# Second layer's keys and values: two column tiles advance together per input tile, and VectorE alternates between two elementwise steps

## The chip, the cores and the metric

The kernel runs on one core of a Trainium2 chip. The metric is the device time in microseconds of one execution, as the median of several runs. A core has five engines that run their own instruction queues and meet on semaphores: TensorE (PE, matrix products), VectorE (DVE), ScalarE (ACT), GpSimd (POOL) and SyncE (SP, here only a queue for DMA transfers).

## The reference

Two transformer-like layers follow each other on 512 latent tokens of width 2048 (plus 256 context tokens in the first). What the change touches is the seam between them: the first layer's output projection and norm, and the second layer's modulation and its projection to keys and values.

```python
    # end of the first layer
    x = x + gate[:, None] * (jnp.concatenate([ya, yb], axis=-1) @ w_out[layer])
    return rmsnorm(x, final_norm_g)
    # start of the second layer
    shift, scale, gate = jnp.split(mod, 3, axis=-1)
    h = x * (1.0 + scale) + shift
    proj = h @ w_in[l]
    q, k, v, g_attn, glu_a, glu_b, g_conv = jnp.split(proj, SPLIT_POINTS, axis=-1)
```

Keys and values together are 512 columns of `proj`.

## The kernel before

All arrays lie transposed: a tile is 128 channels (partitions) by 512 tokens, and `X`, `whole`, `high` and `low` hold 16 of them. The program is a chain of phases, each a block in which every engine has its own instruction list; a phase begins when all engines have ended the one before. The change is in `phase_out`.

**Products in three parts.** A float32 product is made of three matmuls in a rounded format: each operand is split into a rounded part (`high`, `w_high`) and the remainder (`low`, `w_low`), and `column_tile` adds high x high, low x high and high x low into one PSUM bank. One column tile (128 output columns) takes its weights as two halves of 8 input tiles each, so it has 2 x 8 x 3 = 48 matmuls. `parts` holds exactly two split halves.

**Who splits the weights.** Raw halves come by DMA through a ring of four slots (`stream`, on SP's queue). POOL's `split_weights` goes through the halves in order: it waits for the slot (`w_loaded`) and for `S[done]` to show that the half two places earlier has been used, writes the rounded part (L1019) and the remainder (L1021), and counts up `w_used`. PE waits in `column_tile` for `w_used` before each half and counts up `S[done]` at its last matmul of that half.

**The order in `phase_out`.** PE first makes the 16 column tiles of the output projection (halves 0 to 31), then, behind the root of the norm (`o_rt`), four column tiles of keys and values into four PSUM banks (halves 32 to 39), in the order column 0 first half, column 0 second half, column 1 first half, and so on. For the input of these four:

- DVE computes the reciprocal of the root (L2598), then for all 16 tiles `X[:, k]` times the norm's weight and the reciprocal (L2601, "scaling"; both tensor operands lie in SBUF), and after all of them, for all 16 tiles, `low = whole - high` (L2604, "low part"), each behind `o_hh`.
- ACT computes for each tile `whole`, the modulated tile, behind the scaling (`o_n`, L2553), and one tile later `high`, the rounded tile (L2556), which counts up `o_hh`.
- PE's column 0 waits for each tile's low part (`o_hl`); the other three columns find them all there.

L2595 (DVE), ahead of this, adds a finished output column from its PSUM bank to `X`. In later phases L3034 is a convolution step on DVE with its tensors in SBUF, L2822 a matmul of another product.

Of the kernel before, what the change touches and what calls it, by code (L numbers as in the profile page):

```python
# [16 lines left out]
F32 = mybir.dt.float32  # L17
F32R = mybir.dt.float32r
ALU = mybir.AluOpType
# [3 lines left out]
P = 128  # L23
D = 2048
KT = D // P
# [12 lines left out]
HK = KT // 2  # L38
# [20 lines left out]
def loads(half):  # L59

    return (half - RING) // RING * 16
# [2408 lines left out]
def phase_out(nc, e):  # L2470


    io, carve, S, pj, gate, mod2, pr, ones = (e[k] for k in ("io", "carve", "S", "pj", "gate", "mod2", "pr", "ones"))
    ydram, w_used, bias_rows, cst, C = e["ydram"], e["w_used"], e["bias_rows"], e["cst"], e["C"]
    xdram, x_saved, unused = e["xdram"], e["x_saved"], e["unused"]
    high, low = e["high"], e["low"]
    X = carve(KT, LAT)
    whole = carve(KT, LAT)
    sq = carve(2, LAT)
    rstd = carve(LAT)  # L2480
# [4 lines left out]
    half = io["base_o"]  # L2485
    banks = [pj[0][:, 0:LAT], e["xu"][0][:, 0:LAT]]
    kv_banks = banks + [e["xu"][1][:, 0:LAT], pj[2][:, 0:LAT]]
    ring, w_loaded = e["ring"], e["w_loaded"]

    with nc.Block() as block:  # L2490
        @block.gpsimd
        def _(pool):

            pool.memset(unused[:, 0:1], 0.0).then_inc(S["o_r"], 2)
            pool.memset(unused[:, 1:2], 0.0).then_inc(S["o_done"], DONE)
            split_weights(pool, e, "o_done", loads(half), 0, 2 * KT + 8)

        @block.sync
        def _(sp):
            def weights(src, at, s):  # L2500

                sp.wait_ge(w_used, at - RING + s + 1)
                sp.dma_start(ring[:, s], src[s // 2, :, s % 2 * HK:s % 2 * HK + HK]).then_inc(w_loaded[s], 16)

            weights(io["w_out"], half, 0)
            for q in range(8):
                sp.dma_start(whole[:, 2 * q:2 * q + 2], ydram[2 * q:2 * q + 2].rearrange("k p t -> p k t")).then_inc(S[f"o_y{q}"], 16)
                if q == 1:
                    weights(io["w_out"], half, 1)
            weights(io["w_out"], half, 2)  # L2510
            weights(io["w_out"], half, 3)
            sp.dma_start(X[:, 0:4], io["xT"][:, 0:4]).then_inc(S["o_x"], 16)
            sp.dma_start(X[:, 4:KT], io["xT"][:, 4:KT]).then_inc(S["o_xx"], 16)
            stream(sp, e, io["w_out"], half, KT, 1)
            stream(sp, e, io["w_kv"], half + 2 * KT, 4)
            for s in range(RING):
                weights(io["w_2"], half + 2 * KT + 8, s)

        @block.scalar
        def _(act):  # L2520
            act.dma_start(win[0:32], io["win"]).then_inc(S["o_w"], 16)
            for k in range(KT):
                act.wait_ge(S[f"o_y{k // 2}"], 16)
                act.activation(high[:, k], whole[:, k], ACT.Copy).then_inc(S["o_yh"], 1)

            act.wait_ge(S["o_b"], 1)
            act.dma_start(bias_rows, rel[0:16]).then_inc(S["o_bd"], 16)
            copies = bass.AP(tensor=e["bias_copies_t"], offset=0, ap=[[P * 384, 16], [384, P], [1, 384]])
            rows = bass.AP(tensor=bias_rows.tensor, offset=0, ap=[[384, 16], [0, P], [1, 384]])
            skew = bass.AP(tensor=e["bias_copies_t"], offset=127, ap=[[383, P], [P * 384, 16], [1, 256]])  # L2530

            def squares(i):
                for t in range(2):
                    act.wait_ge(S["o_r"], 2 + i * 2 + t + 1)
                    act.wait_ge(S["o_ss"], i * 2 + 1)
                    act.activation(sq[:, t], X[:, bass.ds(i * 2 + t, 1)].rearrange("p a t -> p (a t)"), ACT.Square).then_inc(S["o_sq"], 1)

            squares(0)
            act.wait_ge(S["o_bd"], 16)
            act.dma_start(copies, rows).then_inc(S["o_bd"], 16)  # L2540
            squares(1)
            act.wait_ge(S["o_bd"], 32)
            act.dma_start(e["bias"][:], skew).then_inc(S["o_bd"], 16)
            with act.Fori(2, KT // 2) as i:
                squares(i)
            act.wait_ge(S["o_bd"], 48)
            act.wait_ge(S["o_ss"], KT + 1)
            act.wait_ge(S["o_v"], 1)
            act.activation(rstd[:], pj[2][:, 0:LAT], ACT.Sqrt, bias=eps[:], scale=1.0 / D).then_inc(S["o_rt"], 1)
            act.wait_ge(S["o_done"], DONE + 2 * KT)  # L2550
            for k in range(KT):
                act.wait_ge(S["o_n"], k + 1)
                act.activation(whole[:, k], X[:, k], ACT.Identity, bias=mod2[:, k:k + 1], scale=scl[:, k:k + 1]).then_inc(S["o_h"], 1)  # L2553
                if k:
                    act.wait_ge(S["o_h"], k)
                    act.activation(high[:, k - 1], whole[:, k - 1], ACT.Copy).then_inc(S["o_hh"], 1)  # L2556
            act.wait_ge(S["o_h"], KT)
            act.activation(high[:, KT - 1], whole[:, KT - 1], ACT.Copy).then_inc(S["o_hh"], 1)
            act.dma_start(xdram.rearrange("k p t -> p k t"), X[:]).then_inc(x_saved, 16)

        @block.tensor
        def _(pe):
            pe.wait_ge(S["o_w"], 16)
            pe.matmul(pj[1][0:16, 0:384], pr("rel", 16)[0:32], win[0:32, 0:384], start=True, stop=True).then_inc(S["o_bm"], 1)
            pe.wait_ge(S["o_v"], 2)
            pe.matmul(pj[2][:, 0:LAT], ones, sq[:, 0], start=True, stop=True).then_inc(S["o_ss"], 1)
            for i in range(KT // 2):
                for t in range(2):
                    pe.wait_ge(S["o_r"], 1 + i * 2 + t)
                    column_tile(pe, e, "o_done", banks[t], half + i * 4 + 2 * t + 1, None if i or t else "o_yl")  # L2570
                for t in range(2):
                    pe.wait_ge(S["o_sq"], i * 2 + t + 1)
                    pe.matmul(pj[2][:, 0:LAT], ones, sq[:, t], start=False, stop=True,
                              skip_group_check=True).then_inc(S["o_ss"], 1)
            pe.wait_ge(S["o_rt"], 1)
            for j in range(4):
                column_tile(pe, e, "o_done", kv_banks[j], half + 2 * KT + 2 * j + 1, None if j else "o_hl")

        @block.vector
        def _(dve):  # L2580
            dve.memset(eps[:], 1e-6).then_inc(S["o_v"], 1)
            dve.memset(sq[:, 0], 0.0).then_inc(S["o_v"], 1)
            for k in range(KT):
                dve.wait_ge(S["o_yh"], k + 1)
                dve.tensor_tensor(low[:, k], whole[:, k], high[:, k].bitcast(F32), ALU.subtract).then_inc(S["o_yl"], 1)
            dve.wait_ge(S["o_bm"], 1)
            dve.tensor_tensor(rel[0:16], pj[1][0:16, 0:384], win[0:16, 384:768], ALU.add).then_inc(S["o_b"], 1)
            dve.wait_ge(S["o_x"], 16)
            for i in range(KT // 2):
                if i == 2:  # L2590
                    dve.wait_ge(S["o_xx"], 16)
                for t in range(2):
                    dve.wait_ge(S["o_done"], DONE + i * RING + 2 * t + 2)
                    x, g = X[:, i * 2 + t], gate[:, i * 2 + t:i * 2 + t + 1]
                    dve.scalar_tensor_tensor(x, banks[t], g, x, ALU.mult, ALU.add).then_inc(S["o_r"], 1)  # L2595
            dve.tensor_scalar(scl[:], mod2[:, KT:2 * KT], 1.0, None, ALU.add).then_inc(S["o_v"], 1)
            dve.wait_ge(S["o_rt"], 1)
            dve.reciprocal(rstd[:], rstd[:]).then_inc(S["o_v"], 1)  # L2598
            dve.wait_ge(S["o_v"], 4)
            for k in range(KT):  # L2600
                dve.scalar_tensor_tensor(X[:, k], X[:, k], pr("fng", KT)[:, k:k + 1], rstd[:], ALU.mult, ALU.mult).then_inc(S["o_n"], 1)  # L2601
            for k in range(KT):
                dve.wait_ge(S["o_hh"], k + 1)
                dve.tensor_tensor(low[:, k], whole[:, k], high[:, k].bitcast(F32), ALU.subtract).then_inc(S["o_hl"], 1)  # L2604
            dve.wait_ge(S["o_hl"], KT)


# [680 lines left out]
def extra(a, arr, pack, tiles, cols):  # L3288
# [3 lines left out]
    w = a["w_in_2"]  # L3292
    q, kv, ga, ua, ub, gc = (w[:, a0:a1] for a0, a1 in ((0, 1024), (1024, 1536), (1536, 2560), (2560, 3584), (3584, 4608), (4608, 5632)))
    arr["w_kv"] = tiles(kv)
    two = lambda v: v.reshape(D, 4, 2, P)
    q, ga, ua, ub = two(q), two(ga), two(ua), two(ub)
    arr["w_2"] = tiles(np.stack([q[:, :, 0], q[:, :, 1], ua[:, :, 0], ub[:, :, 0], ua[:, :, 1], ub[:, :, 1], ga[:, :, 0], ga[:, :, 1]], 2)
# [45 lines left out]
```

## Time and profile before

| | us |
|---|---|
| three runs, median (lowest to highest) | 3698.22 (3694.42 to 3699.43) |
| the profiled execution, its own time | 3692.63 |
| its span | 3690.8 |
| PE busy, matmuls | 3144.2 (85%) |
| DVE busy | 1990.8 (54%) |
| ACT busy | 1033.9 (28%) |
| POOL busy | 736.6 (20%) |
| mean granted PE clock | 0.924 |

The span runs from the first to the last instruction of one profiled execution; the rest of its own time lies around it. Busy times are sums over stages with different limits, so the share of one engine says little about one stage: the stage of the change lies at about 2784 to 2847 us of the span. Matmuls are pipelined: a matmul's duration in a row includes time in which the next one runs already, so PE's pace is read from the distance of starts.

### The profile page before, as it was taken

Reading aid. Unit: us, or ns where it says so; the run is one execution under the profiler, and the core shown is the slowest. Engines: PE = TensorE matmul, PEld = TensorE weight load, DVE = VectorE, ACT = ScalarE, POOL = GpSimd, SP = SyncE. Lnnn points to the kernel's source line nnn. Section 1 sums busy time; section 2 is a strip of 40 time slices with the busy share of each in tenths; the row PEclk is TensorE's granted clock in tenths of the full one; section 3 lists DMA queues with packets and bytes.
Section 4 is the critical chain, followed back from the end, with each engine's and each line's share of the span. In section 5 each row is a group of like instructions: output and inputs, shape, how many; then the busy total and the mean of one; then the engine's idle time right before and its main releaser. Section 6 shows DMA issues by size and latency. Waiting matters only on the chain. (4 is left out here: it accounts for less than half of the span.)

```text
span 3690.8 us, 68228 instructions
## 1 busy us (share of the span) xinstructions
PE 3144.2 (85%) x28936; PEld 2597.5 (70%) x28936; DVE 1990.8 (54%) x3438; ACT 1033.9 (28%) x1649; POOL 736.6 (20%) x581
## 2 busy tenths in 40 slices
PE   8769999998999947666776778997997999998897
PEld 1158888886888846666666668886775777886484
DVE  2543555564555435555555656885103489887223
ACT  1313555453433311111111112322103433422202
POOL 0000000000000002122221200000664344465183
PEclk9879999998999978788887889998998999999998
DMA  9122434435454534444454534332623222221321
GB/s 393 58 67 66 150 119 142 134 116 166 150 185 157 157 120 152 133 152 144 131 155 139 165 95 150 118 93 75 217 86 120 75 80 82 79 85 64 113 95 72
DMA packets 263469, 465.88 MB, mean 126 GB/s; under 512 B 110480, under 2 KB 157040, under 8 KB 256800
## 3 DMA queue, kind: packets, MB, share of 16 engines
q1 hardware_dynamic: 217280, 365.12, 30.5%
q0 software_dynamic: 24336, 83.08, 6.9%
q10 hardware_dynamic: 21584, 13.77, 1.3%
q8 instruction: 208, 3.41, 0.4%
q14 instruction: 61, 0.50, 0.0%
HBM read 382.86 MB, written 81.63 MB: 126 GB/s over the span
## 5 line engine op out<-in xcount | busy, mean ns | idle before, releaser
L1038 PE MATMUL pjl<-high,w_high 128*128 128x512 f32 x816 | 328.3, 402 | 25.1 <-DVE low L2604 16.6
L1039 PE MATMUL pjl<-low,w_high 128*128 128x512 f32 x816 | 320.7, 393 | 0.0
L1040 PE MATMUL pjl<-high,w_low 128*128 128x512 f32 x816 | 320.3, 393 | 0.0
L2028 POOL DMA_DIRECT2D arena_r<-in_w_ada x256 | 138.7, 542 | 673.8 <-DVE arena_r L2398 617.2
L3034 DVE SCALAR_TENSOR_TENSOR arena<-arena,par 128x512 f32<-128x512 f32 x232 | 266.2, 1148 | 6.8
L1170 DVE TENSOR_TENSOR wl_in<-ring,wh_in 128x1024 fp32r<-128x1024 f32 x136 | 164.3, 1221 | 133.1 <-ACT wh_in L1163 133.1
L1021 POOL TENSOR_TENSOR w_low<-ring_o,w_high 128x1024 fp32r<-128x1024 f32 x88 | 221.8, 2520 | 6.9
L1151 PE MATMUL pjl<-h_high,wh_in 128*128 128x512 f32 x544 | 214.8, 395 | 9.2 <-DVE wl_in L1170 9.2
L2674 POOL TENSOR_TENSOR w_low<-ring_o,w_high 128x1024 fp32r<-128x1024 f32 x64 | 169.6, 2651 | 253.7 <-ACT w_high L2863 253.0
L2018 POOL MEMSET unused<- 128x1 f32 x2 | 0.1, 100 | 1102.7 <-POOLq L196 1102.7
L1151 PE MATMUL xu<-h_high,wh_in 128*128 128x512 f32 x544 | 220.2, 405 | 0.0
L1019 POOL TENSOR_TENSOR w_high<-ring_o,cst 128x1024 fp32r<-128x1024 f32 x88 | 172.2, 1956 | 235.9 <-PE pjl L1040 87.1
L1151 PE MATMUL xu<-h_high,wl_in 128*128 128x512 f32 x544 | 215.1, 395 | 0.0
L2122 PE MATMUL tp<-cst,arena_r 64*64 64x64 f32 x2304 | 96.4, 250 | 139.0 <-DVE arena_r L2353 137.2
L1151 PE MATMUL pjl<-h_high,wl_in 128*128 128x512 f32 x544 | 214.5, 394 | 0.0
L1151 PE MATMUL xu<-h_low,wh_in 128*128 128x512 f32 x544 | 213.9, 393 | 0.0
L1151 PE MATMUL pjl<-h_low,wh_in 128*128 128x512 f32 x544 | 213.5, 393 | 0.0
L2398 DVE SCALAR_TENSOR_TENSOR arena_r<-arena_r,csk 128x512 f32<-128x512 f32 x240 | 179.2, 747 | 61.0 <-DMA arena_r<-in_w_ada 53.4
L1038 PEld LDWEIGHTS pjl<-high,w_high 128*128 128x128 f32 x816 | 154.9, 190 | 70.2 <-issue 25.9
L2122 PEld LDWEIGHTS tp<-cst,arena_r 64*64 64x64 f32 x2304 | 90.9, 164 | 141.4 <-issue 141.4
L1040 PEld LDWEIGHTS pjl<-high,w_low 128*128 128x128 f32 x816 | 154.9, 190 | 33.4
L1039 PEld LDWEIGHTS pjl<-low,w_high 128*128 128x128 f32 x816 | 155.0, 190 | 32.5 <-issue 1.7
(469 smaller groups left out, 7359.0 us busy)
## 6 DMA issues: line engine op xcount, KB each, us to landing
ring<-in_w_lr SPq DMA_DIRECT2D x136, 512.0 KB, 4.1
arena_r<-in_w_ada POOLq DMA_DIRECT2D x256, 256.0 KB, 3.7
arena<-in_w_ada SPq DMA_DIRECT2D x32, 1024.0 KB, 11.7
ring_o<-in_w_out SPq DMA_DIRECT2D x64, 512.0 KB, 3.6
ring_o<-in_w SPq DMA_DIRECT2D x64, 512.0 KB, 3.5
arena_r<-rk_d SPq DMA_DIRECT2D x47, 384.0 KB, 4.5
rk_d<-arena_p SPq DMA_DIRECT2D x72, 192.0 KB, 1.9
arena_p<-gate_rows SPq DMA_DIRECT2D x32, 386.0 KB, 6.2
```

The lines of the kernel that those rows point to most:

```text
L1019: pool.tensor_tensor(h, w, one, ALU.mult).then_inc(S[done + "h"], 1)
L1021: pool.tensor_tensor(l, w, h.bitcast(F32), ALU.subtract).then_inc(w_used, 1)
L1038: pe.matmul(lat, wh[:, c], ah, start=kk == 0, stop=False)
L1039: pe.matmul(lat, wh[:, c], al, start=False, stop=False)
L1040: last = pe.matmul(lat, wl[:, c], ah, start=False, stop=kk == KT - 1)
L1151: last = pe.matmul(lat, w[:, s, k], a[:, kk, 0:LAT], start=first, stop=final)
L1170: dve.tensor_tensor(e["wl"][:, n % RING], e["ring2"][:, n % 2], e["wh"][:, n % RING].bitcast(F32), ALU.subtract).then_inc(S["p_split"], 1)
L2028: pool.dma_start(late[:, x % LATE], io["w_ada"][8 + x // 16, :, x % 16]).then_inc(S[f"r_lw{x % LATE}"], 16)
L2122: last = [pe.matmul(o[hs, d, u], T[hs, d, u] if l else TT[a % 2][hs, d, u], istk[hs], start=True, stop=True) for hs in HEADS]
L2398: dve.scalar_tensor_tensor(a, late[:, k % LATE], c, a, ALU.mult, ALU.add).then_inc(S["r_lu"], 1)
L2674: pool.tensor_tensor(e["parts"][1][:, s % 2], ring[:, s].rearrange("p k c -> p (k c)"), e["parts"][0][:, s % 2].bitcast(F32), ALU.subtract ...
L3034: link(dve.scalar_tensor_tensor(ca[:], x[:, o:o + LAT], w[:, o:o + 1], ca[:], ALU.mult, ALU.add))
```

## The change

PE makes columns 0 and 1 of the keys and values together: for each input tile, behind its low part, three matmuls for column 0 and three for column 1. It does so over the first halves of both columns, then over the second halves; ahead of each of the two stretches it waits until both halves of the pair are split. Columns 2 and 3 stay as they are, without the waits per tile. DVE runs one loop in which scaling k is followed by low part k-2. On the host, `w_kv` is stored with the second half of column 0 and the first half of column 1 exchanged, so that the stream brings the halves in the new order of use.

```diff
             pe.wait_ge(S["o_rt"], 1)
-            for j in range(4):
-                column_tile(pe, e, "o_done", kv_banks[j], half + 2 * KT + 2 * j + 1, None if j else "o_hl")
+            w_high, w_low = e["parts"]
+            for hf in range(2):
+                pe.wait_ge(w_used, half + 2 * KT + 2 * hf + 2)
+                for k in range(HK):
+                    kk, c = hf * HK + k, slice(k * P, k * P + P)
+                    pe.wait_ge(S["o_hl"], kk + 1)
+                    for j in range(2):
+                        pe.matmul(kv_banks[j], w_high[:, j, c], high[:, kk], start=kk == 0, stop=False)
+                        pe.matmul(kv_banks[j], w_high[:, j, c], low[:, kk], start=False, stop=False)
+                        last = pe.matmul(kv_banks[j], w_low[:, j, c], high[:, kk], start=False, stop=kk == KT - 1)
+                        if k == HK - 1:
+                            last.then_inc(S["o_done"], 1)
+            for j in range(2, 4):
+                column_tile(pe, e, "o_done", kv_banks[j], half + 2 * KT + 2 * j + 1)
...
-            for k in range(KT):
-                dve.scalar_tensor_tensor(X[:, k], X[:, k], pr("fng", KT)[:, k:k + 1], rstd[:], ALU.mult, ALU.mult).then_inc(S["o_n"], 1)
-            for k in range(KT):
-                dve.wait_ge(S["o_hh"], k + 1)
-                dve.tensor_tensor(low[:, k], whole[:, k], high[:, k].bitcast(F32), ALU.subtract).then_inc(S["o_hl"], 1)
+            for k in range(KT + 2):
+                if k < KT:
+                    dve.scalar_tensor_tensor(X[:, k], X[:, k], pr("fng", KT)[:, k:k + 1], rstd[:], ALU.mult, ALU.mult).then_inc(S["o_n"], 1)
+                if k >= 2:
+                    dve.wait_ge(S["o_hh"], k - 1)
+                    dve.tensor_tensor(low[:, k - 2], whole[:, k - 2], high[:, k - 2].bitcast(F32), ALU.subtract).then_inc(S["o_hl"], 1)
...
     arr["w_kv"] = tiles(kv)
+    kv = arr["w_kv"].copy()
+    arr["w_kv"][0, :, HK:KT], arr["w_kv"][1, :, 0:HK] = kv[1, :, 0:HK], kv[0, :, HK:KT]
```

## Rows read from the trace of the kernel before

**Rows 1.** Costliest groups of the page: busy us, mean ns | idle before, its releaser
```profile
L1038 PE MATMUL pjl<-high,w_high 128*128 128x512 f32 x816 | 328.3, 402 | 25.1 <-DVE low L2604 16.6
```

**Rows 2.** Waits from 2782 to 2848: who waited for whom, us in total, times, longest
```profile
PE pjl L1038 <- DVE low L2604: 16.6, 2, 15.6
```

**Rows 3.** Timeline of DVE: start us, us, line, operation, count [idle before]
```profile
2781.41 0.75 DVE L2595 SCALAR_TENSOR_TENSOR arena<-xu,gate,arena 128x512 f32<-128x512 f32 x1 [10.13 <-PE xu L1040]
...
2788.29 10.69 DVE L2601 SCALAR_TENSOR_TENSOR arena<-arena,par 128x512 f32<-128x512 f32 x16
2798.90 7.90 DVE L2604 TENSOR_TENSOR low<-arena,high 128x512 fp32r<-128x512 f32 x13
...
2808.37 4.56 DVE L2604 TENSOR_TENSOR low<-arena,high 128x512 fp32r<-128x512 f32 x2 [0.54 <-ACT high L2556]
```

**Rows 4.** Timeline of ACT, the first modulated and rounded tiles
```profile
2789.14 1.52 ACT L2553 ACTIVATE arena<-arena,mod 128x512 f32<-128x512 f32 x2 [4.27 <-DVE arena L2601]
2790.56 0.61 ACT L2556 ACTIVATE high<-arena 128x512 fp32r<-128x512 f32 x1
2791.08 0.80 ACT L2553 ACTIVATE arena<-arena,mod 128x512 f32<-128x512 f32 x1
```

**Rows 5.** Timeline of PE, matmuls 1 to 3, 24, 45, 46 and 192 of keys and values
```profile
2799.73 0.76 PE L1038 MATMUL pjl<-high,w_high 128*128 128x512 f32 x1 [15.63 <-DVE low L2604]
2800.29 0.63 PE L1039 MATMUL pjl<-low,w_high 128*128 128x512 f32 x1
2800.72 0.63 PE L1040 MATMUL pjl<-high,w_low 128*128 128x512 f32 x1
...
2806.83 0.39 PE L1040 MATMUL pjl<-high,w_low 128*128 128x512 f32 x1
...
2811.59 0.39 PE L1040 MATMUL pjl<-high,w_low 128*128 128x512 f32 x1
2812.98 0.50 PE L1038 MATMUL pjl<-high,w_high 128*128 128x512 f32 x1 [1.00 <-DVE low L2604]
...
2846.25 0.39 PE L1040 MATMUL pjc<-high,w_low 128*128 128x512 f32 x1
```

**Rows 6.** Timeline of POOL, splits of halves 33, 34 and 35
```profile
2781.46 1.90 POOL L1019 TENSOR_TENSOR w_high<-ring_o,cst 128x1024 fp32r<-128x1024 f32 x1 [1.06 <-PE xu L1040]
2783.43 2.34 POOL L1021 TENSOR_TENSOR w_low<-ring_o,w_high 128x1024 fp32r<-128x1024 f32 x1
2807.30 2.29 POOL L1019 TENSOR_TENSOR w_high<-ring_o,cst 128x1024 fp32r<-128x1024 f32 x1 [21.52 <-PE pjl L1040]
...
2814.04 1.90 POOL L1019 TENSOR_TENSOR w_high<-ring_o,cst 128x1024 fp32r<-128x1024 f32 x1 [1.67 <-PE pjl L1040]
2816.01 2.40 POOL L1021 TENSOR_TENSOR w_low<-ring_o,w_high 128x1024 fp32r<-128x1024 f32 x1
```

**Rows 7.** Timeline of POOL at the phase's start; one DVE line: ns min/median/max
```profile
2581.07 2.22 POOL L1019 TENSOR_TENSOR w_high<-ring_o,cst 128x1024 fp32r<-128x1024 f32 x1
2583.37 2.70 POOL L1021 TENSOR_TENSOR w_low<-ring_o,w_high 128x1024 fp32r<-128x1024 f32 x1
...
L3034 DVE SCALAR_TENSOR_TENSOR arena<-arena,par x232: 737/752/2978, 2907.5 to 3364.1; 128x512 f32<-128x512 f32 x116
```

**Rows 8.** Windows: length, PE, PEld, DVE, ACT, POOL busy, PEclk, DMA share, GB/s
```profile
2853.00:2858.00 5.00, 5.00 (x16) 4.32 (x17) 0.00 (x0) 2.02 (x4) 0.30 (x1) 0.50 0.86 228
2858.00:2860.00 2.00, 2.00 (x10) 1.59 (x10) 0.00 (x0) 0.00 (x0) 0.00 (x0) 0.98 0.53 217
```

**Rows 9.** A wait of PE in the next phase, timeline and windows
```profile
3455.78 5.62 PE L2822 MATMUL pjl<-arena,ring_o 128*128 128x512 f32 x9 [3.88 <-DMA ring_o<-in_w_pw]
...
3456.00:3458.00 2.00, 2.00 (x3) 0.92 (x4) 0.00 (x0) 0.00 (x0) 0.00 (x0) 0.50 1.02 397
3458.00:3460.00 2.00, 2.00 (x5) 0.77 (x4) 0.00 (x0) 0.00 (x0) 0.00 (x0) 0.79 1.01 357
```

## The prediction

> **What bounds the kernel now.** TensorE (PE) is the busiest engine of the page, so I looked for the places where it stands still. In the costliest groups the first matmul line of the helper `column_tile` has 25.1 us of idle time ahead of it, 16.6 of them ended by line L2604 [rows 1]; the list of waits of that stretch says that these are two waits, the longer 15.6 us [rows 2]. The reader is to see next what the other engines do in those 15.6 us. On VectorE (DVE) 16 scalings (L2601) run back to back from 2788.29, and only then, at 2798.90, the first low part (L2604) begins [rows 3]. ScalarE (ACT) has the first rounded tile ready at 2790.56 + 0.61 = 2791.17 [rows 4], so low part 0 lies 7.7 us behind its inputs. PE's first matmul comes at 2799.73, 0.83 after low part 0 began, its 45th starts at 2811.59, the 46th only at 2812.98, behind the last low part, and the 192nd and last starts at 2846.25 [rows 5]. From the 46th to the last are 146 steps in 33.27 us, 0.228 a matmul: here PE is the bound. GpSimd (POOL) must split each weight half in two before PE may use it, into a pair of buffers. It has split the first two key halves by 2785.8, then stands still for 21.5 us, and starts the third at 2807.30, released by PE's 24th matmul, which started at 2806.83 [rows 5, 6]. One split alone takes 2814.04 to 2816.01 + 2.40, or 4.37 us, and 24 matmuls take 24 x 0.228 = 5.5: POOL keeps ahead of PE by 1.1 us a half, as long as the two buffers come free one after the other.
>
> **The change part by part.** *DVE's alternation.* It removes and adds no DVE instruction. Scalings 0 to 2 run as now, low part 0 follows when rounded tile 0 is there, about 2791.2 instead of 2798.90, and PE can begin at 2792.05: **7.7 us** earlier. Behind that, a low part waits for ACT, and ACT for a scaling. From a scaling's start to ACT's first operation are 0.85 us (2788.29 to 2789.14), that operation takes 0.71 (2789.14 to 2790.56 are two), rounding 0.61, the hand-over some 0.05, the low part 7.90 / 13 = 0.61 [rows 3, 4]: 2.83 us for two tiles, as one more scaling hides in each round, or 1.41 a tile. The added wait (low part k-2 on its rounded tile) stands in front of scaling k+1 on DVE's queue and so delays ACT; that is in the 1.41.
>
> *PE takes two columns per tile.* Six matmuls need 6 x 0.228 = 1.37 us a tile. The first 44 steps of the kernel before took 11.86 us against 10.03 at 0.228; this 1.83 is PE's slow start (0.43 a step at first, 2800.29 to 2800.72 [rows 5]), and I keep it. Low part 7 is ready for PE at 2792.05 + 7 x 1.41 = 2801.9, PE comes to it at 2792.05 + 42 x 0.228 + 1.83 = 2803.5: no wait. The wait for the last low part, 2812.98 - 2811.59 - 0.23 = **1.16 us**, goes too: those parts are made while PE waits for weights, below. The 192 matmuls themselves stay. The swapped halves in `w_kv` are the same DMAs, and eight loads of this size run far ahead of POOL; I cost them at nothing, under the cover of POOL's wait in [rows 6].
>
> *Weights.* This is what the change pays with. Columns 0 and 1 use both buffers at once and let go of both only at the end of the stretch of 48 matmuls. The new wait before the second stretch asks for both halves of the next pair, and the whole of PE's queue stands behind it. The 45th matmul (the last of column 0's half) starts at 2792.05 + 44 x 0.228 + 1.83 = 2803.9; POOL follows 0.47 after such a start (2806.83, 2807.30 [rows 5, 6]), at 2804.4, and has two halves to split. Undisturbed they take 2 x 4.37 + 0.1 = 8.8 us. DVE is still at its scalings and low parts then, and the two disturb each other: next to low parts one split took 2581.07 to 2583.37 + 2.70, or 5.0 us [rows 7], and the last two low parts of this stretch took 4.56 together [rows 3]. I take 10.1 for two splits: low part 9 starts at 2791.2 + 9 x 1.41 = 2803.9, so six low parts and four scalings are left by then. PE goes on at 2804.4 + 10.1 + 0.05 = 2814.55 in place of 2803.9 + 4 x 0.23 = 2804.8: **stall 1 of 9.75 us** (8.4 undisturbed).
> The scalings have both tensors in SBUF, and such operations on DVE reach 2.98 us beside POOL, against a median of 0.75 [rows 7], whereas the operation at 2781.41, which reads a PSUM bank, took its 0.75 beside the split that ran then [rows 3, 6]. The Trainium skill (SBUF — State Buffer, "Who interferes with whom") says that a DVE operation with two SBUF inputs and a GpSimd operation that reads SBUF exclude each other for the whole instruction. By the skill a scaling too would let one split pass, so that two low parts instead of four come through in stall 1; the sum is the same by both as long as low part 15 comes in time, which is the third rival.
> At the end of the second stretch both buffers come free together again, and the third column needs one half: 0.47 + 4.37 + 0.05 - 4 x 0.228 = **stall 2 of 3.98 us**. POOL splits the next half while PE uses this one (4.37 < 5.5), so from there on all runs as before.
>
> *The clock.* After a pause PE runs at the lower of its two levels, 1.2 GHz, and a step costs 0.43 instead of 0.23, 0.47 us lost per slow microsecond. After the pause before this stretch the loss was 1.83, from above; after the one at the phase's end the granted clock was 0.50 from 2853 to 2858 and 0.98 in the two microseconds behind [rows 8], 5 us or 2.4 lost. Stall 1 is of their kind (9.75 us): **2.1**. The row nearest to stall 2 is a wait of 3.88 us; behind it the clock was 0.50, and 0.79 from 3458 to 3460, so slow from 3455.78 to about 3458.85 [rows 9]: 3.07 x 0.47 = **1.45**. The bounds are 1.45 and 2.4 for stall 1, nothing and 2.4 for stall 2; a gain is excluded, since PE went at 0.228 a step there before, the pace of the upper level, 2.4 GHz.
>
> *Sum:* -7.7 - 1.16 + 9.75 + 2.1 + 3.98 + 1.45 = **+8.4 us**. The next phase starts behind PE's last matmul and moves with it. Against the profiled execution (span 3690.8, 3692.63 with what lies around it) this is 3701.0; the median of the runs shown is 5.6 above it, so that the time to expect is 3698.2 + 8.4 = 3706.6.
>
> **The rivals.**
> 1. *POOL is not in the way:* PE starts 7.7 us earlier and all splits hide. -7.7 - 1.16 = -8.9, 3689.3. It needs a third split that starts before PE's 24 matmuls of a half are over. Against it: in [rows 6] the third split starts on PE's release and never ahead. For it is only that such splits hide in the rest of the kernel. 0.06.
> 2. *The clock holds in stall 2:* one place, the restart for the third column, one price, 1.45. Then +6.95, 3705.2, and no slower by the bound used here. It decides on the granted clock at that restart: 1.00 or 0.50. For it: the stall is short, and it also comes out when the splits run undisturbed in stall 1 (+7.05). Against it: [rows 9]. 0.27.
> 3. *A third wait:* DVE gets so little done beside POOL that the last low parts come late in the second stretch. At full clock PE reaches tile 15 at 2814.55 + 42 x 0.228 = 2824.1. If DVE did nothing from 2804.4 to 2814.5, it would have some six tiles' work left, 6 x 1.41 = 8.5, so low part 15 would be there at 2823.8: on the edge. Each operation more that is held costs about 2 us; with two, +12, 3710. 0.10.
>
> **How the numbers follow.** My forecast (0.57) is 3706.6. A measurement of this kernel tells from no change what is over 0.2%, 7.4 us. With the bounds on stall 1 (8.4) and on the clock (1.45, 0) the sum falls to +5.0; with 2.4 twice it is +9.7, and with the third wait +12. The runs shown spread by 5 us, so I take 1.5 more on either side: 3700 to 3712. Only rival 1 lies outside. The forecast splits into slower 0.51 and same 0.06, since its low end is under 7.4; rival 2 into same 0.25 and slower 0.02; rival 3 is slower, rival 1 faster. Faster 0.06, same 0.31, slower 0.63.
>
> **What would show it.** In the changed kernel: the first key matmul at about 2792 (if not, the alternation failed); POOL's third split at about 2804, next to a fourth with no pause, both over 2 x 4.37; two waits of PE on w_low of 9 to 10 and about 4 us; granted clock 0.50 behind both; PE's last matmul of the phase about 8 us later than 2846.25. I am wrong if PE's wait for POOL is under 5 us in all, if DVE's pace is far from 1.41 us a tile, or if the next phase doesn't move with PE's end.

## The result, and the profile after

The changed kernel takes 3710.11 us (median of 17 runs) where the kernel before takes 3701.43 (17 runs beside it): 8.7 us more, a ratio of 1.0028 with a 95% interval of 1.0018 to 1.0037. It is slower, by about a quarter of a percent; the interval doesn't hold 1.

The two profiled spans, 3690.8 and 3707.7 us, differ by more, 16.9. Of these 6.5 lie ahead of the change, where the code is the same: DVE's reciprocal starts at 2784.90 before and at 2791.40 after. So from here on I measure **the stage**: from the start of that reciprocal to the start of the last key/value matmul. It lasts 2846.25 - 2784.90 = 61.35 us before and 2863.04 - 2791.40 = 71.64 after, 10.3 more. From that matmul to the end of the span are 844.6 and 844.7 us, so what follows moves with PE's end.

PE's timeline after (start us, us, line, operation, count, idle before and its releaser): the first matmul, the 48th, the restart behind it, the 96th, the restart behind it, the last.

```profile
2798.54 0.76 PE L2583 MATMUL pjl<-high,w_high 128*128 128x512 f32 x1 [7.95 <-DVE low L2617]
...
2811.52 0.39 PE L2585 MATMUL xu<-high,w_low 128*128 128x512 f32 x1
2821.05 0.80 PE L2583 MATMUL pjl<-high,w_high 128*128 128x512 f32 x1 [9.14 <-POOL w_low L1021]
...
2834.71 0.39 PE L2585 MATMUL xu<-high,w_low 128*128 128x512 f32 x1
2838.87 0.80 PE L1038 MATMUL xu<-high,w_high 128*128 128x512 f32 x1 [3.77 <-POOL w_low L1021]
...
2863.04 0.39 PE L1040 MATMUL pjc<-high,w_low 128*128 128x512 f32 x1
```

The wait on the low parts is now 7.95 us instead of 15.63 [rows 5], and two new waits on POOL's `w_low` stand behind the 48th and the 96th matmul. POOL's timeline over the same time shows why:

```profile
2789.92 2.34 POOL L1021 TENSOR_TENSOR w_low<-ring_o,w_high 128x1024 fp32r<-128x1024 f32 x1
2811.31 1.89 POOL L1019 TENSOR_TENSOR w_high<-ring_o,cst 128x1024 fp32r<-128x1024 f32 x1 [19.05 <-PE pjl L2585]
2813.28 2.67 POOL L1021 TENSOR_TENSOR w_low<-ring_o,w_high 128x1024 fp32r<-128x1024 f32 x1
2815.91 2.34 POOL L1019 TENSOR_TENSOR w_high<-ring_o,cst 128x1024 fp32r<-128x1024 f32 x1
2818.33 2.67 POOL L1021 TENSOR_TENSOR w_low<-ring_o,w_high 128x1024 fp32r<-128x1024 f32 x1
2834.51 1.89 POOL L1019 TENSOR_TENSOR w_high<-ring_o,cst 128x1024 fp32r<-128x1024 f32 x1 [13.51 <-PE pjl L2585]
2836.48 2.34 POOL L1021 TENSOR_TENSOR w_low<-ring_o,w_high 128x1024 fp32r<-128x1024 f32 x1
```

POOL stands idle for 19.05 us (in the first 6.3 of them PE still waits for its first input) and for 13.51, released both times by the end of column 0's half, and in the two new waits PE stands idle while POOL works. Before, POOL's pause of 21.52 us [rows 6] began 14 us ahead of PE's first matmul, and none of PE's waits behind it was on POOL. In the first new wait POOL's four operations take 2811.31 to 2821.00, 9.69 us, each next to one DVE operation, which is held up. DVE's timeline shows low parts 0 and 9, the four operations beside POOL, and the last two low parts; the two lines behind it have ns min/median/max of all 16:

```profile
2797.70 0.69 DVE L2617 TENSOR_TENSOR low<-arena,high 128x512 fp32r<-128x512 f32 x1 [0.84 <-ACT high L2556]
...
2810.01 0.68 DVE L2617 TENSOR_TENSOR low<-arena,high 128x512 fp32r<-128x512 f32 x1
...
2811.49 2.26 DVE L2617 TENSOR_TENSOR low<-arena,high 128x512 fp32r<-128x512 f32 x1
2813.68 2.82 DVE L2614 SCALAR_TENSOR_TENSOR arena<-arena,par 128x512 f32<-128x512 f32 x1
2816.42 2.38 DVE L2617 TENSOR_TENSOR low<-arena,high 128x512 fp32r<-128x512 f32 x1
2818.72 2.82 DVE L2614 SCALAR_TENSOR_TENSOR arena<-arena,par 128x512 f32<-128x512 f32 x1
...
2824.21 1.29 DVE L2617 TENSOR_TENSOR low<-arena,high 128x512 fp32r<-128x512 f32 x2 [0.57 <-ACT high L2556]
```
```profile
L2614 DVE SCALAR_TENSOR_TENSOR arena<-arena,par x16: 739/746/2823, 2794.8 to 2822.1; 128x512 f32<-128x512 f32 x16
L2617 DVE TENSOR_TENSOR low<-arena,high x16: 680/691/2375, 2797.7 to 2824.8; 128x512 fp32r<-128x512 f32 x16
```

And the windows of the changed kernel (length, busy time of PE, PEld, DVE, ACT, POOL, then the granted clock, DMA share, GB/s) have the lower clock, 0.50, behind each of the two waits and 1.00 some microseconds later:

```profile
2822.00:2827.00 5.00, 5.00 (x13) 3.91 (x12) 2.79 (x5) 2.69 (x5) 0.00 (x0) 0.50 0.78 282
2828.00:2834.50 6.50, 6.50 (x31) 5.34 (x30) 0.00 (x0) 0.00 (x0) 0.00 (x0) 1.00 1.03 386
2839.00:2844.00 5.00, 5.00 (x12) 3.94 (x13) 0.00 (x0) 0.00 (x0) 4.04 (x2) 0.50 0.27 105
2845.00:2863.00 18.00, 18.00 (x81) 14.90 (x80) 0.00 (x0) 0.00 (x0) 8.59 (x4) 1.00 0.22 76
```

### The profile page after: what moved, and what is told of

Read it like the earlier page. It is cut to its first block and busy times, and to the rows that moved or that the text cites. A ratio compares the mean times of both kernels' runs of the same rounds, so it can differ in the third digit from the quotient of the medians.

```text
span 3707.7 us, 68228 instructions
## 1 busy us (share of the span) xinstructions
PE 3157.1 (85%) x28936; PEld 2607.8 (70%) x28936; DVE 1994.6 (54%) x3438; ACT 1035.2 (28%) x1649; POOL 736.2 (20%) x581
```

## The experiments

The theory was that the early start is real and that what costs is the pair of buffers: two columns at once take and release both, so that POOL and PE work in turn. Its rivals were that DVE's alternation itself costs, that the clock alone does, and that DVE and POOL next to each other do. For all ten kernels this table has the stage, from the one profile that each has, and for the changed kernel and the eight experiments the ratio of the whole kernel's time to the kernel before, with its interval (5 to 17 runs of each, 17 to 29 of the kernel before beside them). Differences of the stage are under 0.4% of the whole, so several of the intervals hold 1 or overlap; the argument rests on the stage.

| kernel | stage, us | against before | ratio (95% interval) |
|---|---|---|---|
| before | 61.35 | | |
| changed | 71.64 | +10.3 | 1.0028 (1.0018 to 1.0037) |
| dve_alone | 63.86 | +2.5 | 1.0001 (0.9990 to 1.0011) |
| pe_alone | 75.65 | +14.3 | 1.0042 (1.0029 to 1.0055) |
| own_waits | 63.02 | +1.7 | 1.0004 (0.9993 to 1.0015) |
| busy_pe | 66.38 | +5.0 | 1.0019 (1.0010 to 1.0027) |
| psum_inputs | 68.50 | +7.2 | 1.0013 (1.0004 to 1.0023) |
| first_halves | 58.79 | -2.6 | 0.9991 (0.9980 to 1.0001) |
| third_buffer | 59.95 | -1.4 | 0.9989 (0.9979 to 0.9999) |
| third_psum | 53.21 | -8.1 | 0.9960 (0.9946 to 0.9973) |

**dve_alone: the alternation without the two columns.** The kernel before with the changed DVE loop; PE's lines and `w_kv` as before.

```diff
-            for k in range(KT):
-                dve.scalar_tensor_tensor(X[:, k], ...
-            for k in range(KT):
-                dve.wait_ge(S["o_hh"], k + 1)
-                dve.tensor_tensor(low[:, k], ...
+            for k in range(KT + 2):
+                if k < KT:
+                    dve.scalar_tensor_tensor(X[:, k], ...
+                if k >= 2:
+                    dve.wait_ge(S["o_hh"], k - 1)
+                    dve.tensor_tensor(low[:, k - 2], ...
```

> The kernel before with DVE's alternation alone; PE keeps the old order (column after column) and w_kv its old layout. The stage is measured from the start of DVE's reciprocal to the start of the last key/value matmul: 61.35 us before, 71.64 changed. My theory (the early start is real, what costs is that two columns at once leave POOL no free buffer): PE starts 7.7 us earlier, column 0 is then paced by the low parts at about 1.41 us a tile and held up where POOL's third split (about 5 us beside DVE) lets only two DVE operations pass, so it ends some 3 us later than before; no wait of PE on w_low over 1 us; stage 64 to 66, 3 to 5 us slower than before. Rival (alternation alone brings the 7.7 us): stage 53 to 55. Rival (the alternation itself is what costs): stage 71 to 72.

63.86, just under the 64 to 66 expected. PE began 7.14 us into the stage, as in the changed kernel and 7.7 earlier than before, and the stage is still 2.5 us longer: the low parts set the pace of column 0, and the largest wait behind its start falls where POOL's third split runs (2809.81 to 2814.70). PE's timeline and DVE's at that place:

```profile
2815.30 0.79 PE L1038 MATMUL pjl<-high,w_high 128*128 128x512 f32 x1 [4.02 <-DVE low L2605]
```
```profile
2810.11 2.38 DVE L2602 SCALAR_TENSOR_TENSOR arena<-arena,par 128x512 f32<-128x512 f32 x1
2812.42 2.83 DVE L2605 TENSOR_TENSOR low<-arena,high 128x512 fp32r<-128x512 f32 x1
```

So the early start alone gains nothing, because one column can't use it: its three matmuls a tile take 0.68 us, and the low parts come every 1.37. Over the whole kernel the difference is within what can be measured.

**pe_alone: the two columns without the alternation.** The changed kernel with DVE's old loops.

```diff
-            for k in range(KT + 2):
-                if k < KT:
-                    dve.scalar_tensor_tensor(X[:, k], ...
-                if k >= 2:
-                    dve.wait_ge(S["o_hh"], k - 1)
-                    dve.tensor_tensor(low[:, k - 2], ...
+            for k in range(KT):
+                dve.scalar_tensor_tensor(X[:, k], ...
+            for k in range(KT):
+                dve.wait_ge(S["o_hh"], k + 1)
+                dve.tensor_tensor(low[:, k], ...
```

> The changed kernel with DVE's old order (16 scalings, then 16 low parts); PE takes two columns per tile as in the change. My theory: PE starts as late as before; both waits on POOL stay, the first without disturbance from DVE (about 8.4 us), the second 3.9, each with slow clock behind it (2.1 to 2.9 and 1.5 to 2.5); the wait for the last low part (1.16) is gone. Stage 61.35 - 1.16 + 8.4 + 2.5 + 3.9 + 2 = 77, 15 to 16 us slower than before, 5 slower than the change. Rival (the alternation is what costs): stage 61 to 63.

75.65 where 77 was expected, and its three waits are those expected (engine, line waited for: us, times, longest):

```profile
PE pjl L2583 <- DVE low L2616: 15.6, 1, 15.6
PE pjl L2583 <- POOL w_low L1021: 8.0, 1, 8.0
PE xu L1038 <- POOL w_low L1021: 3.8, 1, 3.8
```

With the old DVE order the stage is longest of all, so the alternation isn't what costs. The slow clock behind the two waits cost less than in the changed kernel: the 48 matmuls behind the first took 2829.88 to 2842.24, 12.36 us for 47 steps that take 10.72 at full clock, a loss of 1.6. The first matmul behind each of the two waits on POOL:

```profile
2829.88 0.79 PE L2583 MATMUL pjl<-high,w_high 128*128 128x512 f32 x1 [8.04 <-POOL w_low L1021]
...
2846.40 0.50 PE L1038 MATMUL xu<-high,w_high 128*128 128x512 f32 x1 [3.77 <-POOL w_low L1021]
```

**own_waits: one buffer at a time behind the first stretch.**

```diff
-            for hf in range(2):
-                pe.wait_ge(w_used, half + 2 * KT + 2 * hf + 2)
...
+            for j in range(2):
+                pe.wait_ge(w_used, half + 2 * KT + 2 + j + 1)
+                for k in range(HK):
+                    kk, c = HK + k, slice(k * P, k * P + P)
+                    pe.wait_ge(S["o_hl"], kk + 1)
...
+                last.then_inc(S["o_done"], 1)
```

> The changed kernel, but after the first stretch column 0 goes through its second half and then column 1, each half with its own wait for POOL. My theory: the first wait shrinks to one split beside DVE (4.5 to 5 us), the second (3.9) goes, since the buffers come free one after the other again; the last low parts then come late (about 10 us after the restart of the splits, as they do in the change), which may hold column 0 for some 3 to 6 us more; stage 63 to 66, 6 to 8 us faster than the change. Rival (the clock or DVE is what costs, not the pair of buffers): stage 70 to 72.

63.02, at the low end of the 63 to 66 expected and 8.6 us less than the changed kernel. The wait for one split is 4.1 us, the second wait is gone, and late low parts hold column 0, which now goes through its second half alone, for 2.1:

```profile
PE pjl L2592 <- POOL w_low L1021: 4.1, 1, 4.1
PE pjl L2592 <- DVE low L2625: 2.1, 2, 1.6
```

Of the 8.6 us, 6.4 are waits: counted as in the table of terms below, 9.30 + 3.93 = 13.2 us became 6.8. The other 2.2 are slow steps that went with them.

**busy_pe: the clock by itself.** PE runs matmuls that serve nothing in the two waits.

```diff
             for hf in range(2):
+                if hf:
+                    for _ in range(38):
+                        pe.matmul(pj[1], high[:, 0, 0:P], high[:, 0], start=True, stop=True)
                 pe.wait_ge(w_used, half + 2 * KT + 2 * hf + 2)
...
+            for _ in range(14):
+                pe.matmul(pj[1], high[:, 0, 0:P], high[:, 0], start=True, stop=True)
             for j in range(2, 4):
```

> The changed kernel with matmuls that serve nothing (38 in the first wait on POOL, 14 in the second, into an unused PSUM bank) so that PE isn't idle there. They take 38 x 0.228 = 8.7 and 14 x 0.228 = 3.2 us, less than the waits (9.30 and 3.93). My theory: the granted clock stays 1.00 through both waits and the two losses of the changed kernel's profile (2.94 and 2.51 us) go: stage 71.64 - 5.4 = 66.2, about 5 us faster than the change. Rival (the slow steps behind the waits have another cause than PE's pause): no difference, 71 to 72.

66.38, with 66.2 expected. The granted clock stays at 1.00 behind both waits:

```profile
2822.00:2829.00 7.00, 6.38 (x29) 5.01 (x28) 4.65 (x6) 3.13 (x5) 0.85 (x1) 1.00 0.60 208
2838.00:2858.00 20.00, 20.00 (x88) 16.56 (x89) 0.00 (x0) 0.00 (x0) 12.72 (x6) 1.00 0.33 106
```

So the lower clock behind the waits comes from PE's own pause, and by these two profiles it cost the changed kernel 5.3 us of the 10.3. The waits themselves stay. In the time of the whole kernel the gain isn't shown: 1.0019 and 1.0028 have intervals that overlap.

**psum_inputs: one of DVE's two inputs in PSUM.** The changed kernel; of the two tensors that each of DVE's two steps reads, one lies in PSUM.

```diff
-            dve.reciprocal(rstd[:], rstd[:]).then_inc(S["o_v"], 1)
+            dve.reciprocal(rstd_p, rstd[:]).then_inc(S["o_v"], 1)
...
-                    dve.tensor_tensor(low[:, k - 2], whole[:, k - 2], high[:, k - 2].bitcast(F32), ALU.subtract)...
+                    dve.tensor_tensor(low[:, k - 2], whole_p[(k - 2) % 3], high[:, k - 2].bitcast(F32), ALU.subtract)...
...
+                if k >= 3:
+                    act.wait_ge(S["o_hl"], k - 2)
-                act.activation(whole[:, k], X[:, k], ACT.Identity, ...
+                act.activation(whole_p[k % 3], X[:, k], ACT.Identity, ...
```

> The changed kernel, but DVE's two steps read one of their two tensors from PSUM: the reciprocal is written to a PSUM bank, and ACT writes the modulated tile to one of three PSUM banks in turn (with a wait until its low part is done). My theory: what slows DVE and POOL beside each other is that both read two tensors from SBUF, so the disturbance goes: POOL's four operations in the first wait take 8.6 us instead of 9.68, DVE's stay at 0.7 to 0.8 us instead of 2.3 to 2.8; the waits on POOL stay (8.3 and 3.9) and so do the losses behind them; stage 70 to 71, 1 us faster than the change. Rival (some other contention): POOL 9.7, DVE 2.3 to 2.8, stage 71.6.

All 32 DVE operations now take the same time, also beside POOL (ns min/median/max):

```profile
L2618 DVE SCALAR_TENSOR_TENSOR arena<-arena,par,tp x16: 736/739/748, 2808.4 to 2828.2; 128x512 f32<-128x512 f32 x16
L2621 DVE TENSOR_TENSOR low<-tp,high x16: 679/689/693, 2811.3 to 2830.9; 128x512 fp32r<-128x512 f32 x16
```

POOL's four operations took 8.60 us, as expected, and the wait of PE on POOL fell from 9.1 to 8.1. The stage is 68.50, shorter than the 70 to 71 expected, and the rest is the clock. PE's restart behind the first wait, its 96th matmul, and the restart behind the second:

```profile
2833.50 0.80 PE L2587 MATMUL pjl<-high,w_high 128*128 128x512 f32 x1 [8.06 <-POOL w_low L1021]
...
2846.04 0.39 PE L2589 MATMUL xu<-high,w_low 128*128 128x512 f32 x1
2850.20 0.50 PE L1038 MATMUL xu<-high,w_high 128*128 128x512 f32 x1 [3.77 <-POOL w_low L1021]
```

The losses behind the two waits were (2846.04 - 2833.50) - 10.72 = 1.8 and (2873.50 - 2850.20) - 95 x 0.228 = 1.6 us here, against 2.9 and 2.5 in the changed kernel's profile. The second wait was equally long in both (3.77 us), so the length of a pause alone doesn't give its cost.

**first_halves: late low parts out of the way.** As own_waits, but PE takes the first halves of all four columns and then the second halves; `w_kv` is laid out in that order.

```diff
+            for n in range(2 * KT, 2 * KT + 8):
+                if n == 2 * KT + 1:
+                    continue
+                pe.wait_ge(w_used, half + n + (2 if n == 2 * KT else 1))
+                for k in range(HK):
+                    kk, c = (n - 2 * KT) // 4 * HK + k, slice(k * P, k * P + P)
+                    if n == 2 * KT or n >= 2 * KT + 4:
+                        pe.wait_ge(S["o_hl"], kk + 1)
+                    for m in ((n, n + 1) if n == 2 * KT else (n,)):
+                        bank, (wh, wl) = kv_banks[m % 4], (w_high[:, m % 2], w_low[:, m % 2])
...
```

> As own_waits, but behind the first stretch PE takes the first halves of columns 2 and 3 and only then the second halves of all four, each with its own wait (w_kv laid out in that order). Two buffers as before. My theory: the wait for one split beside DVE (4.5 us) and slow clock behind it (1.5 to 3) stay; the waits for late low parts that own_waits has (2.12 - 0.23 and 0.92 - 0.23 us, and slow clock behind them) go, since tiles 8 to 15 come 11 us later; stage 7.1 + 13.0 + 4.5 + 143 x 0.2275 + 1.5 to 3 = 58.6 to 60.1, 1 to 3 us faster than before. Rival (low parts were not what held own_waits): 62 to 64.

58.79, as expected and 4.2 us less than own_waits: the wait for one split stayed at 4.1 us, the waits on late low parts went. It is the first version whose stage is shorter than before.

**third_buffer: the wait on POOL gone.** As first_halves, with room for a third split half (one more rounded part and remainder) for the eight key/value halves. The lines that find room for it in SBUF are left out of the cut.

```diff
+                env["third"] = (sb("w_high3", [P, HK * P], F32R, scope=third), sb("w_low3", [P, HK * P], F32R, scope=third))
...
-                pool.wait_ge(S[done], DONE + first + i * RING + s - 1)
+                if n > 2 * KT:
+                    pool.wait_ge(S["o_done"], DONE + n - 2)
...
-                        bank, (wh, wl) = kv_banks[m % 4], (w_high[:, m % 2], w_low[:, m % 2])
+                        bank, (wh, wl) = kv_banks[m % 4], slots[(m - 2 * KT + 2) % 3]
```

> As first_halves, with a third pair of split buffers for the keys and values, so that POOL has split column 2's first half before PE comes to it (at about 3.9 us before DVE's first scaling ends it is done, without disturbance). My theory: no wait of PE on w_low is left; POOL then splits on without pause beside DVE's last scalings and low parts and lets only one DVE operation pass per operation of its own, so that tiles 13 to 15 may come late for the second halves (2 to 6 us); stage 7.1 + 13.0 + 143 x 0.2275 = 52.7 without and 55 to 59 with that wait, 2 to 6 us faster than before. Rival (the buffers are not what makes PE wait): 58 to 60 like first_halves.

59.95: about what the rival expected, yet not for its reason. No wait on POOL is left; all of PE's waits in the stage's matmuls are on DVE, 4.0 us beside the 8.0 at the start:

```profile
PE pjl L2601 <- DVE low L2633: 12.0, 4, 8.0
```

and DVE is held by POOL, which now splits without pause; the last three low parts took 7.94 us together:

```profile
2823.08 7.94 DVE L2633 TENSOR_TENSOR low<-arena,high 128x512 fp32r<-128x512 f32 x3
```

The cause is the one expected (tiles 13 to 15 late); the size was just over the 55 to 59 I gave it. I had no term for slow steps behind these waits of 0.96, 1.34 and 1.79 us, but the granted clock fell some 1.5 us behind the last of them, and cost about 1.6 us:

```profile
2833.00:2835.00 2.00, 2.00 (x6) 1.61 (x5) 0.00 (x0) 0.00 (x0) 1.92 (x2) 0.50 1.07 384
```

**third_psum: both remedies.** third_buffer with the edit of psum_inputs.

> third_buffer and psum_inputs together. My theory: neither a wait on POOL nor a late low part is left; stage 7.1 + 13.0 + 143 x 0.2275 = 52.7 to 54, with the granted clock at 1.00 from some 12 us into the stage on; 7 to 9 us faster than before (0.2%), 17 to 19 faster than the change. Rival (another bound shows up, as ACT's or DVE's pace): 55 or more, with waits of PE on low.

53.21, as expected. Behind the start PE waits for nothing any more, and the granted clock is 1.00 from 2809 on (12.6 us into the stage); a window of it:

```profile
PE pjl L2605 <- DVE low L2637: 7.9, 1, 7.9
```
```profile
2817.00:2849.00 32.00, 32.00 (x142) 26.26 (x141) 5.09 (x8) 4.83 (x8) 20.82 (x10) 1.00 0.59 214
```

Its time is 3688.99 us (5 runs) beside 3701.15 of the kernel before, 0.9960 (0.9946 to 0.9973): it beats both kernels. The stage explains 8.1 us of that; the interval begins at 10, and where the rest lies these profiles don't show: the time ahead of the stage alone ranges from 2784.9 to 2805.0 us in the ten of them. Nor is it shown which of its parts could be left out, since first_halves with PSUM inputs and two buffers wasn't run.

## Why the prediction held, step by step

The medians moved by 8.7 us where 8.4 were forecast, and 3710.11 lies in the range given. That the two numbers are so close is in part luck: the interval of the ratio is 6.7 to 13.7 us, the profile has 10.3, and the three runs that the forecast of 3706.6 started from lay 3.2 us under the median of 17. None of the three signs of being wrong came: PE's waits for POOL were 12.9 us and not under 5, DVE's pace was 1.37 us a tile beside 1.41, and the next phase moved with PE's end. In the profile, the terms of the sum against what the rows above show (a step at full clock is 0.228 us):

| term | forecast | measured | from |
|---|---|---|---|
| earlier start | -7.7 | -7.7 | first matmul 7.14 us into the stage, 14.83 before |
| wait for the last low part | -1.16 | -1.16 | no such wait |
| slow start of the first stretch | 0 | +0.4 | 2811.52 - 2798.54 - 10.72 = 2.26, for 1.83 |
| stall 1 | 9.75 | 9.30 | 2821.05 - 2811.52 - 0.23 |
| clock behind it | 2.1 | 2.94 | 2834.71 - 2821.05 - 10.72 |
| stall 2 | 3.98 | 3.93 | 2838.87 - 2834.71 - 0.23 |
| clock behind it | 1.45 | 2.51 | 2863.04 - 2838.87 - 95 x 0.228 |
| sum | +8.4 | +10.3 | stage 71.64 - 61.35 = 10.3 |

*The alternation.* Right. Low part 0 began at 2797.70 and low part 9 at 2810.01, 1.37 us a tile where 1.41 was forecast, and PE didn't wait within the first stretch. dve_alone shows what the prediction only implies by its six matmuls a tile: the early start is of use to two columns, not to one.

*The buffers.* Right: pe_alone keeps both waits without the alternation, own_waits, with one shorter wait in place of the two, is 8.6 us faster, third_buffer has none.

*DVE beside POOL.* Right in kind, a little too large: the four operations of two splits took 9.69 us instead of 10.1. By the Trainium skill's rule (SBUF — State Buffer, "Who interferes with whom") the scalings, with two SBUF inputs, would be held as well as the low parts. The trace agrees: scalings of up to 2.82 us in the changed kernel, and none over 0.75 in psum_inputs, where one input lies in PSUM. Two low parts came through beside POOL's four operations, the number that the prediction gives by that rule.

*The clock.* The mis-sized terms are these two: 2.94 and 2.51 us in the changed kernel's profile instead of 2.1 and 1.45, both beyond my bounds of 2.4. In pe_alone and psum_inputs the second pause, of the same length, cost 1.6, and the first, 1.1 us shorter, 1.6 to 1.8. I had taken 2.1 from between two rows and 1.45 from a single one; they gave the mechanism, but not its spread. These two terms were 1.9 us too small together, the first stretch 0.4, and stall 1 was 0.45 too large, which is the way from 8.4 to 10.3.

*The rivals.* The first (POOL not in the way) fell on POOL's own rows. The second (the clock holds in stall 2) fell on the 0.50 at 2839 to 2844. The third (a third wait, on the last low parts) didn't come in the changed kernel: the last low part was done at 2825.50, when PE, slow behind its pause, was at the 11th matmul of the second stretch; at full clock it would have come to tile 15 at 2821.05 + 42 x 0.228 = 2830.6. I had put it on the edge by letting DVE do nothing beside POOL, where four operations came through. The wait was real all the same. As soon as the splits came earlier or PE faster it appeared, in own_waits (2.1 us) and third_buffer (4.0).

## What to carry to other kernels

When an engine is made to start earlier by taking two streams at once, count the buffers that its suppliers fill: two streams over a double buffer turn a pipeline into a relay, here 13 us of waits for 7.7 of gain. A pause of the matrix engine can cost more than its length (1.6 to 2.9 us more behind the waits on POOL in the changed kernel, pe_alone and psum_inputs), so add the slow steps behind it, and take them as a range. The gain was kept by three steps together: the first halves of all columns first, one more buffer, and DVE's inputs moved out of POOL's way. The buffer without the last showed a wait on the low parts, the PSUM inputs alone kept both waits on POOL.

## What the runs showed that I had not expected

The same pause of 3.77 us cost 2.5 us of slow steps in the changed kernel and 1.6 in pe_alone and psum_inputs. In the changed kernel the first matmul behind it was slow already (0.80 us); in the other two it took 0.50, and the slow steps began with the third or fourth. Each is one execution, and PE had not done the same up to there in the three kernels. Where it had, the kernels nearly agree: behind the wait of 7.9 us at the stage's start the first 48 matmuls lost 2.2 to 2.5 us in seven kernels. What sets the cost of a pause these runs don't show.

And DVE and POOL, when both have work queued, go in turn: in the changed kernel's first wait each of POOL's four operations let exactly one DVE operation pass, so that a DVE step of 0.69 us took up to 2.4 and a scaling of 0.75 up to 2.8, while POOL's first operation lost nothing and the other three 0.3 to 0.45 us each; a PSUM input for DVE removed it.
